# Twelve matmuls of zeros between the two token blocks' transposes at thirteen norms

## The diff under test

A method `keep_warm` waits until bank 0 is free and issues twelve matmuls of a 128x128 and a 128x512 tile of zeros into it; nothing reads the result. `turn_blocks` calls it between block 0 and block 1 where it serves a norm of the tokens, except at the start of each layer of the second stack. That is 13 places: four mixer norms, four cross norms, three feed forward norms, two norms after the memory attention of the second stack. The wait for the tile of zeros moves from `seed_sums` to the kernel's start.

```diff
+WARM = 12
...
+    def keep_warm(self):
+
+        self.claim(0)
+        for _ in range(WARM):
+            self.eng.matmul(self.m.psum[:, 0, :], self.m.zeros[:, 0:P], self.m.zeros[:], start=True, stop=False,
+                            skip_group_check=True)
+
     def turn_blocks(self, src, tiles, after=None):
 
         for b in range(TB):
+            if b == 1 and after == "norm" and not self.tag.startswith("second"):
+                self.keep_warm()
             for j in range(tiles):
...
     def memory_keys_values(self):
+        self.wait_ge("vec", "zeros")
         self.wait_ge("mem_in")
...
     def seed_sums(self):
 
-        self.wait_ge("vec", "zeros")
         for k in range(4):
```

## The program it belongs to

```python
for i in range(4):                      # first stack
    y = mixer[i](x)                     # sliding attention, recurrence, latent attention, sliding attention
    x = layer_norm(ALPHA * x + y, ln_g[i, 0], ln_b[i, 0])
    x = layer_norm(ALPHA * x + memory_cross_attention(x, mem_k, mem_v, x_w_q[i], x_w_o[i]), ln_g[i, 1], ln_b[i, 1])
    x = layer_norm(ALPHA * x + conv_glu_ffn(x, f_w_up[i], f_conv_w[i], f_conv_b[i], f_w_down[i]), ln_g[i, 2], ln_b[i, 2])
h = x
for layer in range(2):                  # second stack
    xn, mn = rmsnorm(h, norm_mix[layer]), rmsnorm(mem, norm_mem[layer])
    heads = concat(mix(xn), memory_attention(qm, mn, w_mem_kv[layer]))
    h = h + merge_heads(heads) @ w_out[layer]
    h = h + conv_ffn(rmsnorm(h, norm_ffn[layer]), w_up[layer], conv_w[layer], conv_b[layer], w_down[layer])
return rmsnorm(h, norm_final)
```

## Baseline

| | before |
|---|---|
| time, median of 3 | 2310.67 us (2309.27 to 2310.91) |
| the profiled execution | 2310.89 us, span 2309.6 us |
| TensorE matmuls | 2127.5 us, 92% of the span, 13749 instructions |
| VectorE | 1571.5 us, 68% |
| ScalarE | 1181.4 us, 51% |
| chain that ended last | PE 80%, DVE 12%, ACT 4% |
| TensorE's mean granted clock | 0.958 |

### One profiled run, no edit

One profiled execution on the slowest core, in us unless ns is written; L12 is line 12 of the kernel. 1 busy time (PEld: TensorE's weight loads), 2 busy tenths in 40 slices (PEclk: granted clock), 3 DMA queues, 4 the chain that ended last, 5 costly groups with the idle time before them and its releaser, 6 DMA issues.

```text
span 2309.6 us, 34030 instructions
## 1 busy us (share of the span) xinstructions
PE 2127.5 (92%) x13749; PEld 1926.2 (83%) x13749; DVE 1571.5 (68%) x2603; ACT 1181.4 (51%) x2031; POOL 92.2 (4%) x160
## 2 busy tenths in 40 slices
PE   7888999898899989899988898998988999989998
PEld 7767899797799978789977688997977998868997
DVE  4675777787576777577777747677465766765776
ACT  4444455483365554445544435554544555554554
POOL 3000000000000010000000000001000000000000
PEclk9999999998999999999989899999989999999999
DMA  9413666455366553356653246664604665424662
GB/s 283 135 55 112 180 191 182 140 164 165 97 203 192 176 153 118 112 180 192 181 162 110 88 130 194 191 190 126 201 28 146 196 188 182 150 74 130 197 184 93
DMA packets 436204, 356.23 MB, mean 154 GB/s; under 512 B 15858, under 2 KB 381686, under 8 KB 436048
## 3 DMA queue, kind: packets, MB, share of 16 engines
q1 hardware_dynamic: 429296, 332.49, 47.7%
q0 software_dynamic: 6752, 21.57, 2.7%
HBM read 352.97 MB, written 1.05 MB: 153 GB/s over the span
## 4 chain that ended last, share of the span: by engine, by line
PE 80%; DVE 12%; ACT 4%; issue 2%; POOL 1%; DMA 1%; SPq 0%; DVEq 0%; ACTq 0%
PE psum L491 20%; PE psum L493 20%; PE psum L492 20%; PE psum L903 14%; PE psum L809 2%; PE psum L796 2%; DVE stat L1674 1%; DVE w_lo L1408 1%; DVE xt_lo L1423 1%; DVE x_tok L1762 1%; PE psum L766 1%; DVE e L1669 1%; ACT w_hi L1021 1%; DVE n_tok L1740 1%; DVE small L1743 1%
## 5 line engine op out<-in xcount | busy, mean ns | idle before, releaser
L1408 DVE TENSOR_TENSOR w_lo<-w_raw,w_hi 128x1024 fp32r<-128x1024 f32 x639 | 751.4, 1224 | 205.6 <-ACT w_hi L1021 203.7
L491 PE MATMUL psum<-xt_hi,w_hi 128*128 128x256 f32 x2744 | 792.4, 289 | 24.8 <-DVE w_lo L1408 15.5
L492 PE MATMUL psum<-xt_lo,w_hi 128*128 128x256 f32 x2744 | 789.2, 288 | 0.0
L493 PE MATMUL psum<-xt_hi,w_lo 128*128 128x256 f32 x2744 | 788.8, 287 | 0.0
L1021 ACT CAST w_hi<-w_raw 128x1024 fp32r<-128x1024 f32 x639 | 645.9, 1049 | 107.0 <-PE psum L493 76.6
L491 PEld LDWEIGHTS psum<-xt_hi,w_hi 128*128 128x128 f32 x2744 | 540.7, 197 | 34.7 <-DVE xt_lo L1423 11.2
L492 PEld LDWEIGHTS psum<-xt_lo,w_hi 128*128 128x128 f32 x2744 | 540.7, 197 | 4.4
L493 PEld LDWEIGHTS psum<-xt_hi,w_lo 128*128 128x128 f32 x2744 | 539.5, 197 | 0.0
L1831 DVE SCALAR_TENSOR_TENSOR qt<-psum,par,qt 128x255 f32<-128x255 f32 (+1 forms) x528 | 218.1, 476 | 165.0 <-ACT qt L1327 164.9
L491 PE MATMUL psum<-w_hi,xt_hi 128*128 128x512 f32 (+4 forms) x700 | 255.6, 365 | 10.5 <-DVE xt_lo L1423 9.8
L493 PE MATMUL psum<-w_hi,xt_lo 128*128 128x512 f32 (+4 forms) x700 | 252.6, 361 | 0.0
(11 more groups left out here) (213 smaller groups left out, 1967.7 us busy)
## 6 DMA issues: line engine op xcount, KB each, us to landing
w_raw<-in_f_w_up_dram SPq DMA_DIRECT2D x176, 512.0 KB, 5.1
w_raw<-in_f_w_down_dram SPq DMA_DIRECT2D x88, 512.0 KB, 5.1
w_raw<-in_w_up_dram SPq DMA_DIRECT2D x88, 512.0 KB, 5.2
w_raw<-in_w_down_dram SPq DMA_DIRECT2D x44, 512.0 KB, 5.0
w_raw<-in_x_w_q_dram SPq DMA_DIRECT2D x32, 512.0 KB, 4.7
w_raw<-in_x_w_o_dram SPq DMA_DIRECT2D x32, 512.0 KB, 4.8
w_raw<-in_a_w_qkv_dram SPq DMA_DIRECT2D x24, 512.0 KB, 4.7
w_raw<-in_w_in_fox_dram SPq DMA_DIRECT2D x20, 512.0 KB, 4.7
```

The costliest lines, as they stand in the source:

```text
L491: self.eng.matmul(out, stat[0], mov[0], start=first, stop=False)
L492: self.eng.matmul(out, stat[0], mov[1], start=False, stop=False)
L493: return self.eng.matmul(out, stat[1], mov[0], start=False, stop=last)
L1408: self.up(self.eng.tensor_tensor(self.m.lo[:, s, :], self.m.raw[:, s, :], self.m.hi[:, s, :].bitcast(F32), ALU.subtract), "w_lo", u)
```

## Forecast, written ahead of the run

TensorE was taken as the bound, idle behind each norm until VectorE normalises the second block, then at half clock. 19 us at best, 13 us with the clock falling at one norm in three, gave 2297 us, range 2287 to 2309 us.

## Timing with the edit

The edit hardly moved the run time (-0.16%).

The kernel with the zeros takes 2306.23 us (2301.24 to 2310.22, 20 runs) against 2310.01 us (2307.45 to 2312.54, 20 runs) before: 3.8 us faster, ratio 0.9984 with a 95% interval of 0.9977 to 0.9991. It is a small gain, clear of noise, of a quarter of the size that was forecast. The executions spread over 9 us, and the profiled one is among the slowest of them, 2310.22 us with a span of 2308.9 us.

What follows compares the result with a forecast made beforehand.

Steps and rivals of the forecast that it cites:

- best case of 19 us: Sum over the norms if the clock stays at 2.4 GHz: 4 x 2.3 + 4 x 2.0 + 2 x 1.0 us.
- A mixer's norm wins 2.3 us.: At each of four mixer norms the zeros fit into the wait; transposes and products at full clock win 2.3 us.
- The 0.6 us from earlier transposes: At a mixer's norm, the transposes win 0.6 us if the clock stays at 2.4 GHz.
- one in three: Behind the zeros TensorE is partly busy for 2 us, so the clock still falls at about one norm in three.
- the clock's term: At a mixer's norm, products behind it run at full instead of half clock, winning half of 3.4 us, 1.7 us.
- A cross norm wins 2.0 us.: At each of four cross norms, half of 5 us at half clock is won, less up to 0.5 us of delay.
- The delay of up to 0.5 us: At a cross norm the zeros overrun the wait by some 0.9 us, costing up to 0.5 us of delay.
- At a feed forward's norm about 0.: The clock has already fallen, so the zeros start at half speed, overrun by over 1 us and win that back.
- Each memory norm wins 1 us.: At the second stack's two memory norms, an overrun of 1.5 us stands against 2 to 3 us won.
- The other side: Clock falls later anyway; overruns at cross, feed forward and memory norms stay, 4 to 8 us, for 2317 us; slower: chance 0.07.

## Review

### Why the direction was right and the size was not

The forecast was 2297 us, 13.7 us faster than the 2310.67 us known then, from a best case of 19 us. Measured were 3.8 us. That 2306 us lies within the range that was given says little, as the range reached up to 2309 us.

The main cause: keeping the clock up won 1.0 us a norm at the four mixer norms and 1.3 us at three of the four cross norms, by the start of the 121st product behind each, counted from the last matmul ahead of the norm's first transpose, not 2.3 and 2.0 us, and nothing at the fourth cross norm, the three feed forward norms and the two memory norms. That makes 7.9 us, counted by norms. With zeros at the mixer norms alone the kernel was at 0.9977 of the time before (5.4 us), at the cross norms alone at 0.9987 (3.1 us), at the feed forward norms alone and at the memory norms alone at 0.9999 each.

The 51 us of half clock that went away look like more than they were. By the averages of ten traces (the two kernels and eight variants of them), some 20 us of them lay in the first 120 products behind the four mixer and the first three cross norms, where they count. Another 15 us lay in the waits ahead of these products, where a faster TensorE only waits longer. At each feed forward norm the first 120 products ran 3.0 us less at half clock, but began 1.0 us later, on average, and the 121st came no earlier (31.6 us against 31.7).

- **"A mixer's norm wins 2.3 us."** Two steps failed. The 0.6 us from earlier transposes do not exist: the first product waits for VectorE's second low part, since it writes the two banks from which these parts are read. It started 6.76 us behind the last product of the sum ahead with zeros and 6.78 without. And the clock fell anyway at 9 of the 16 mixer norms in the four traces with twelve zeros there, not at one in three. The size of the clock's term, 1.7 us, was right where the clock held: the 121st product came at 21.2 us, against 22.7 where it fell and 23.0 on average without zeros. That it was right has some luck in it. The forecast took half of 3.4 us, but a microsecond at half clock costs 0.44 us here, as products start 0.21 us apart at half clock and 0.12 at full; and behind the mixer norms without zeros they ran at half clock for 4.0 us on average. All together that makes 1.0 us a norm instead of 2.3.
- **Why it fell.** The forecast saw that TensorE is only partly busy behind the zeros. With the gaps filled by further zeros until the first product, the clock held at all four mixer norms and the 121st product came at 21.2 us each time. At the first three cross norms, where the twelve zeros end later and TensorE stands idle behind them for 1.2 us and not 1.8 us, the clock held at all 12 in four traces. In two executions of the changed kernel with the same stretch ahead of the first mixer norm's products (1.50 and 1.47 us busy in 3) it fell in one and held in the other. So the same gap can be harmless or not, and the kernel's own work alone does not decide it. The Trainium skill, "TensorE: Matmul & The Clock Gate", section "What's actually happening", says that the hardware looks at TensorE's activity in a rhythm that runs freely and does not start anew with a kernel. The two executions, one of 2308.9 us where it fell and one of 2297.5 us where it held, fit that.
- **"A cross norm wins 2.0 us."** The delay of up to 0.5 us was right (0.42). The gain was read from one norm, whose products ran at half clock for 5.0 us; the average is 3.9 us, each worth 0.44 us. Over 18 such norms in six traces without zeros there the 121st product came at 20.8 to 22.3 us, 21.65 on average; with zeros at 20.3 to 20.4 in all 12. That is 1.3 us, at three norms. At the fourth, in the last layer of the first stack, it came at 27.0 without and 27.2 with zeros: there the products wait for weights, because VectorE normalises the second stack's memory from 1395.39 us and makes the next low part of weights at 1400.14. Products at a faster clock only wait longer, 4.9 us in the changed kernel against 2.9 us before. The forecast took this norm for one like the others.
- **"At a feed forward's norm about 0."** Right on its own, 0.9999. In company it is less sure: without the zeros at these and the memory norms the ratio is 0.9973, with them 0.9984 twice, so they may take back some 2.5 us, but the intervals overlap. The traces show that it differs by execution. In one of the changed kernel all twelve zeros ran at half clock (5.31 us), the first products were 1.6 to 1.9 us late at all three norms, and the stretches from these norms to the next mixer norms took 331.3 us together. In another it was 4.33 us, 0.35 to 0.5 us and 324.9 us. Without zeros there the stretches took 327.8 us on average.
- **"Each memory norm wins 1 us."** It did not: 0.9999. The overrun was nearly right, 1.2 us to the first product where 1.5 was forecast, but the clock gave no more than that back, not 2 to 3 us. Behind the first of the two the products wait 6.6 us for weights; behind the second the 121st product comes at 20.36 us with zeros and at 20.1 on average without.
- **The other side**, slower by 4 to 8 us because the overruns stay, did not happen, as the clock held at every cross norm until the products ran. The overruns at the feed forward and memory norms did stay, but the clock paid for them.

What stays open: of the 7.9 us that the norms' timelines show, 3.8 were measured. The mixer and cross norms together, with no zeros elsewhere, gave 0.9973 (4.2 to 8.3 us), which the 7.9 us fit. The 2.5 us that the zeros at the feed forward and memory norms may take back close part of the gap; the cause of the rest is not shown. And filling the mixer norms up made those norms 1.5 us better wherever the clock had fallen, and the kernel no faster than the twelve zeros did. In the two traces the difference was lost behind the last cross norm, where the two kernels are the same code: 923.3 us against 918.8, and 919.4 to 920.2 in three other traces with the same code there. Whether the filling has a part in that, one trace of it can't tell.

### What to carry to other kernels

Before filling a wait with work that only keeps the clock up, ask what ends the wait behind it: a clock that is held until VectorE or the weights are waited for is worth nothing there. Look at the gaps that the filling leaves in front of the first real matmul, too: here the clock fell at 9 of 16 norms where they stayed open and at none of four where they were filled. Where the clock is already down as the filling starts, it takes longer itself (3.9 to 5.4 us instead of 3.0) and can make the next product late. Judge such a change by many executions; two profiles of one kernel were 11.4 us apart here, three times the gain.

### What was not expected of the hardware

The clock fell with no long idle stretch: in the first mixer's norm after the change, TensorE was busy for 1.50 us of the 3 us ahead of it, and no gap was longer than 0.79 us. It did not come back at once under full load either: from 179.30 us it was at half until 182.6, and where the zeros met a low clock, all twelve could pass (5.31 us) before it rose. And the same kernel's executions differ by where these falls lie: in the trace of the kernel before the clock was low from 65 to 72 us, in all nine others it was full there.
